# Input products of three FFNs as seven block products a chunk (Strassen's scheme), in one inference step on one core

**Profiler page.** The page is one execution under the profiler, slowest core; times in us unless marked ns, Lnnn a source line. Parts: engine busy times, 40 slices in busy tenths (PEclk is TensorE's granted clock), DMA queues, the critical chain, the costliest instruction groups (busy, mean ns, idle before and its releaser), DMA issues.

```text
span 2608.5 us, 48344 instructions
## 1 busy us (share of the span) xinstructions
PE 2510.4 (96%) x19836; PEld 2362.8 (91%) x19836; DVE 1285.4 (49%) x1788; ACT 745.5 (29%) x1104; POOL 751.4 (29%) x439
## 2 busy tenths in 40 slices
PE   8999999997699999999999999999979999999999
PEld 8999999763467999999999999999978689999999
DVE  5333355767753533334533334677658752433333
ACT  3222132221243212222312222322657431222222
POOL 3311341243002433033433033300662214331130
PEclk9999999997589999999999999999989869999999
DMA  4223223345032222222222322423341012222322
GB/s 157 92 90 113 94 86 114 113 129 182 1 109 103 81 97 76 101 81 76 102 96 71 108 81 69 146 84 129 153 178 51 25 42 84 94 78 85 111 73 90
DMA packets 61004, 250.58 MB, mean 96 GB/s; under 512 B 9376, under 2 KB 25888, under 8 KB 41056
## 3 DMA queue, kind: packets, MB, share of 16 engines
q1 hardware_dynamic: 56672, 223.94, 24.7%
q0 software_dynamic: 4224, 25.17, 2.9%
HBM read 233.58 MB, written 15.49 MB: 95 GB/s over the span
## 4 chain that ended last, share of the span: by engine, by line
PE 89%; DVE 4%; POOL 3%; issue 3%; ACT 1%; DMA 0%; DVEq 0%; POOLq 0%; ACTq 0%
PE acc L598 47%; PE acc L628 22%; PE acc L753 4%; PE acc L1054 1%; PE acc L2001 1%; PE acc L2072 1%; POOL xT L2466 1%; PE acc L1075 1%; PE acc L911 1%; PE acc L821 1%; PE acc L2048 1%; PE acc L1063 1%; PE acc L2041 1%; POOL wl L2457 1%; PE acc L1043 1%
## 5 line engine op out<-in xcount | busy, mean ns | idle before, releaser
L598 PE MATMUL acc<-xh,wh 128*128 128x268 f32 (+1 forms) x3344 | 685.7, 286 | 20.0 <-DVE xl L410 16.2
L598 PE MATMUL acc<-xl,wh 128*128 128x268 f32 (+1 forms) x3344 | 685.6, 286 | 0.0
L598 PE MATMUL acc<-xh,wl 128*128 128x268 f32 (+1 forms) x3344 | 683.3, 285 | 0.0
L598 PEld LDWEIGHTS acc<-xh,wh 128*128 128x128 f32 x3344 | 521.2, 189 | 21.1 <-issue 16.1
L401 DVE TENSOR_TENSOR wl<-raw,wh 128x2048 fp32r<-128x2048 f32 x185 | 429.4, 2321 | 203.8 <-ACT wh L342 203.7
L598 PEld LDWEIGHTS acc<-xh,wl 128*128 128x128 f32 x3344 | 522.0, 189 | 0.0
L598 PEld LDWEIGHTS acc<-xl,wh 128*128 128x128 f32 x3344 | 521.3, 189 | 0.0
L342 ACT ACTIVATE wh<-raw 128x2048 fp32r<-128x2048 f32 x194 | 370.4, 1909 | 509.5 <-PE acc L628 412.4
L553 POOL TENSOR_TENSOR gh<-scr,ones 128x536 f32 (+1 forms) x88 | 94.6, 1076 | 950.1 <-DVE scr L430 950.1
L423 DVE TENSOR_TENSOR scr<-acc,rstd 128x536 f32<-128x536 f32 (+1 forms) x88 | 62.7, 713 | 514.4 <-PE acc L598 514.3
L628 PE MATMUL acc<-gh,wh 128*128 128x268 f32 (+1 forms) x1408 | 287.7, 286 | 0.9 <-POOL gl L554 0.9
(11 more groups left out here) (425 smaller groups left out, 2996.4 us busy)
## 6 DMA issues: line engine op xcount, KB each, us to landing
raw<-in_w_ffn_in SPq DMA_DIRECT2D x88, 1024.0 KB, 4.8
raw<-in_w_ffn_out SPq DMA_DIRECT2D x32, 768.0 KB, 4.3
raw<-in_w_ssd_in SPq DMA_DIRECT2D x21, 1024.0 KB, 4.8
raw<-in_w_ffn_out SPq DMA_DIRECT2D x32, 640.0 KB, 3.9
raw<-in_w_attn_in SPq DMA_DIRECT2D x9, 1024.0 KB, 4.9
kic<-in_kpages SPq DMA_DIRECT2D x64, 128.0 KB, 2.8
xT<-in_state_ssm SPq DMA_DIRECT2D x8, 1024.0 KB, 6.8
out_hs<-xT SPq DMA_DIRECT2D x8, 1024.0 KB, 5.0
```

What stands on the lines that cost most here:

```text
L598: mm = nc.tensor.matmul(acc[:, slot * 4 + 2 * t + h, 0:(N - lo) // 2], w[:, slot, c:c + P], x[:, kt, half_of(lo, h)], start=(kt == 0 and w ...
```

**Starting point.**

- time, median of 3 runs: 2654.77 us (2654.63 to 2655.89)
- span of the profiled execution, first to last instruction: 2608.5 us
- the profiled execution's own time: not given by the page
- PE busy: 2510.4 us, 96% of the span, 19836 matmuls
- DVE busy: 1285.4 us, 49%
- ACT busy: 745.5 us, 29%
- POOL busy: 751.4 us, 29%
- mean granted PE clock: 0.956

**Task.**

```python
def rms_norm(x, g):
    xf = x.astype(jnp.float32)
    y = xf * lax.rsqrt(jnp.mean(xf * xf, axis=-1, keepdims=True) + EPS)
    return (y * g.astype(jnp.float32)).astype(x.dtype)

def swiglu_ffn(x, g, w_in, w_out):
    h = rms_norm(x, g) @ w_in
    a, b = jnp.split(h, 2, axis=-1)
    return (jax.nn.silu(a) * b) @ w_out
...
        xp = xp + 0.5 * swiglu_ffn(xp, norm_ffn_a[i], w_ffn_a_in[i], w_ffn_a_out[i])
...
        xp = xp + 0.5 * swiglu_ffn(xp, norm_ffn_b[i], w_ffn_b_in[i], w_ffn_b_out[i])
```

**Patch.** In FFNs f = 1, 2 and 3 (the second to fourth) the first four chunks of `in{f}0` stay as they were. The 18 others (8 in the first group, 10 in the second) are treated as a product of 2 by 2 blocks: K in two halves of 512 features, the chunk's 256 columns of weights in the gate's 128 and b's 128, the tokens in two halves of 268 (260 for f = 3). Strassen's scheme (in Winograd's form) needs seven block products where eight were made, of sums of blocks: weights A11, A12, A22, S1 to S4, and seven combinations of x: B11, B22, B21, DIF, SUM, T3, T4. A block product (`times`) is 4 x 3 = 12 matmuls of 268 columns that add up in one bank; product numbers 1 to 7 run as 1, 6 (of the next chunk), 4, 3, 5, 7, 2.

The combinations of x are made once for an FFN, during its four plain chunks, in four rounds of DVE, ACT and DVE (`x_mix`, `x_high`, `x_low`); x is scaled by 1/rms in them, so the blocked chunks' results need no scaling. For each blocked chunk DVE makes four sums of weight blocks, ACT casts six pieces, DVE makes six low parts, and five output steps of DVE put the products together (`add_u`, `add_v`, `out_12`, `out_22`, `out_21`), with ACT's copy of product 1 (`keep_p`). The product of SiLU and b, and the low part of the hidden tile, are POOL's; its high part is ACT's. Buffers are laid over others, and some semaphores are shared; the order of the other stages stays.

```diff
+PLAIN = 4
...
+EARLY = {1: 0, 7: 1, 5: 2, 6: 3}
+LATE = {2: 0, 4: 1, 3: 2}
+B11, B22, B21, DIF, SUM, T3, T4 = range(7)
+MOVING = {1: B11, 2: B21, 3: B22, 4: T4, 5: DIF, 6: SUM, 7: T3}
...
+    def pe_blocked(pe, f, g):
...
+        def times(n, number, out, start, done):
+
+            s, c0 = (e, EARLY[number] * QUAD) if number in EARLY else (1 - e, LATE[number] * QUAD)
+            m0 = MOVING[number] * hc
+            for i in range(4):
+                if g == 0 and number == 1 and n - 1 not in BLOCKED:
+                    pe.wait_ge(low_part, x_count(f, i))
+                c = c0 + i * P
+                for w, low in ((wh, 0), (wh, 1), (wl, 0)):
+                    mm = nc.tensor.matmul(acc[:, bank(n, out), 0:hc], w[:, s, c:c + P], x_part(f, low, i)[:, m0:m0 + hc],
+                                          start=(start and i == 0 and w is wh and not low), stop=(i == 3 and w is wl),
+                                          skip_group_check=True)
+            mm.then_inc(done, 1)
...
+            pe.wait_ge(epilogue_done, n + 1)
+            pe.wait_ge(low_part, part(n, 3))
+            times(n, 5, 2, True, product)
+            pe.wait_ge(parts_out, out_count(n, 1))
+            times(n, 7, 1, False, product)
+            pe.wait_ge(p_kept, q + 1)
+            pe.wait_ge(low_part, part(n, 4))
+            times(n, 2, 0, False, product)
+            if n + 1 in BLOCKED:
+                first_two(n + 1)
+            pe.wait_ge(parts_out, out_count(n, 2))
+            pe.wait_ge(low_part, part(n, 5))
+            times(n, 4, 1, False, product)
+            pe.wait_ge(parts_out, out_count(n, 3))
+            pe.wait_ge(wl_ready, n + 1)
+            times(n, 3, 2, False, chunk_done)
...
+        def x_high(i):
+
+            act.wait_ge(mixed_ready, x_mixed_count(f, i))
+            if i == 0 and f == 1:
+                act.wait_ge(kv_out_done, 48)
+            nc.scalar.activation(x_part(f, 0, i)[:, 0:7 * hc], mixed[:, hc:8 * hc], ACT.Copy).then_inc(high_part, 1)
...
+        for n in range(n0, last + 1):
+            high_s4(n)
+            if n < last:
+                high_a11(n + 1)
+            else:
+                act.wait_ge(product, PRODUCT[n, 7])
+                act_round(act, last + 1, 0, 0)
+            if n > n0:
+                silu_12(n - 1)
+            if n < last:
+                high_s2(n + 1)
+                high_s31(n + 1)
+            silu_11(n)
+            if n > n0:
+                high_hidden(n - 1)
+            if n < last:
+                keep_p(n + 1)
+                high_a12(n + 1)
+                high_a22(n + 1)
+        silu_12(last)
+        high_hidden(last)
...
+        def x_mix(i):
+
+            if i:
+                dve.wait_ge(low_part, x_count(f, i - 1))
+            for half in range(2):
+                t = i + 4 * half
+                ins = nc.vector.scalar_tensor_tensor(slot_of(2 * half, 2), xT[:, t, lo:N], gains[:, k, t:t + 1], rstd[:, lo:N],
+                                                     ALU.mult, ALU.mult)
+                chain.link(ins) if half else ins.then_inc(dve_side, 1)
+            chain.link(nc.vector.tensor_tensor(slot_of(4, 4).rearrange("p (a s n) -> p s a n", a=2, s=2)[:, 0],
+                                    slot_of(1, 2).rearrange("p (a n) -> p a n", a=2),
+                                    slot_of(0).unsqueeze(1).broadcast_to([P, 2, hc]), ALU.subtract))
+            chain.link(nc.vector.scalar_tensor_tensor(slot_of(5), slot_of(4), -1.0, slot_of(2), ALU.mult, ALU.subtract))
+            nc.vector.scalar_tensor_tensor(slot_of(7), slot_of(5), -1.0, slot_of(3), ALU.mult, ALU.subtract).then_inc(mixed_ready, 1)
+
+        def x_low(i):
+
+            dve.wait_ge(high_part, x_count(f, i))
+            nc.vector.tensor_tensor(x_part(f, 1, i)[:, 0:7 * hc], slot_of(1, 7), x_part(f, 0, i)[:, 0:7 * hc].bitcast(F32),
+                                    ALU.subtract).then_inc(low_part, 1)
...
+        def add_u(n):
+
+            q = BLOCKED[n]
+            dve.wait_ge(product, PRODUCT[n, 6])
+            dve.wait_ge(p_kept, q + 1)
+            dve.wait_ge(hid_ready, gb + tile_of(f, g, n) - 1)
+            nc.vector.tensor_tensor(silu_a[:, n % 2, half_of(lo, 0)], acc[:, bank(n, 1), 0:hc], p_of(n), ALU.add).then_inc(parts_out, 1)
...
+        def weights_ahead(n):
+
+            sums_31(n)
+            low_a11(n)
+            sum_2(n)
+            low_s2(n)
+            low_s31(n)
+            sum_4(n)
+
+        if g == 0:
+            dve_rest(dve, base + 1, 0, 0)
+            dve_rstd(dve, chain, k)
+            out(0)
+            x_mix(0)
+            x_low(0)
+            join(0)
+            dve_rest(dve, base + 2, 0, 0)
+            x_mix(1)
+            x_low(1)
+            out(1)
+            join(1)
+            dve_rest(dve, base + 3, 0, 0)
+            x_mix(2)
+            x_low(2)
+            out(2)
+            x_mix(3)
+            x_low(3)
+            join(2)
+            weights_ahead(n0)
+            out(3)
+            join(3)
+        else:
+            dve_residual(dve, f"out{f}0", 0.5, ahead=False, before_last=lambda: weights_ahead(n0))
+        low_a12(n0)
+        for n in range(n0, last + 1):
+            add_u(n)
+            if n > n0:
+                out_12(n - 1)
+            low_a22(n)
+            if n < last:
+                sums_31(n + 1)
+                low_a11(n + 1)
+                sum_2(n + 1)
+            add_v(n)
+            if n < last:
+                low_s2(n + 1)
+            out_22(n)
+            low_s4(n)
+            if n < last:
+                low_s31(n + 1)
+                sum_4(n + 1)
+                low_a12(n + 1)
+            else:
+                dve_rest(dve, last + 1, 0, 0)
+            out_21(n)
+        out_12(last)
...
+            if n in BLOCKED:
+                q = BLOCKED[n]
+                pool.wait_ge(a_read, q + 1)
+                pool.wait_ge(parts_out, out_count(n, 4))
+                pool.wait_ge(silu_ready, gb + j + 1)
+                nc.gpsimd.tensor_tensor(hid[:, slot, lo:N], hid[:, slot, lo:N], silu_a[:, slot, lo:N], ALU.mult).then_inc(hid_ready, 1)
+                pool.wait_ge(gh_ready, q + 1)
+            else:
+                pool.wait_ge(hid_ready, gb + j + 1)
+                chain.link(nc.gpsimd.tensor_tensor(h, hid[:, slot, lo:N], ones[:, 0:1].broadcast_to([P, N - lo]), ALU.mult))
+            nc.gpsimd.tensor_tensor(l, hid[:, slot, lo:N], h.bitcast(F32), ALU.subtract).then_inc(g_ready, 1)
```

More of the change, by code:

```diff
@@ L449, in dve_residual_low, with dve_residual @@
         dve_low(dve, k, DT - 1)
-    def dve_residual(dve, section, scale, tiles=1, ahead=True):
+    def dve_residual(dve, section, scale, tiles=1, ahead=True, before_last=None):
         base, count = BASE[section], COUNT[section]
@@ L642, in ffn_norm_k, with x_count, x_mixed_count, f_of @@
         return NORM[f"ffn{f}"]
+    def x_count(f, i):
+        return sum(1 for n in BLOCKED if n < BASE[f"in{f}0"]) * 5 + 4 * (f - 1) + i + 1
+    def x_mixed_count(f, i):
+        return sum(1 for n in BLOCKED if n < BASE[f"in{f}0"]) * 4 + 4 * (f - 1) + i + 1
+    def f_of(n):
+        return 1 if n < BASE["in20"] else 2 if n < BASE["in30"] else 3
+    def part(n, which):
+        return 5 * BLOCKED[n] + 4 * f_of(n) + which
+    def mixed_count(n, which):
+        return 4 * BLOCKED[n] + 4 * f_of(n) + which
@@ new lines, in out_count, with strassen_of, tile_of, early @@
+    def out_count(n, which):
+        return 4 * BLOCKED[n] + which
+    def strassen_of(f, g):
+        base = BASE[f"in{f}{g}"]
+        return [n for n in range(base, base + COUNT[f"in{f}{g}"]) if n in BLOCKED]
+    def tile_of(f, g, n):
+        return n - BASE[f"in{f}{g}"]
+    def early(f, g):
+        return strassen_of(f, g)[0] % 2
+    def half_count(f):
+        return (N - (META if f == 3 else 0)) // 2
+    def quads(n):
+        return raw[:, n % 2].rearrange("p (k i t c) -> p t k i c", k=2, i=4, t=2)
@@ new lines, in quad, with bank, sp_blocked @@
+    def quad(ap, b, count=1):
+        return ap[:, b * QUAD:(b + count) * QUAD].rearrange("p (i c) -> p i c", c=P)
+    def bank(n, which):
+        return 4 * (n % 2) + which
+    def sp_blocked(sp, f, g):
+        base = BASE[f"in{f}{g}"]
+        for j in range(COUNT[f"in{f}{g}"]):
+            n = base + j
+            if n - 2 in BLOCKED:
+                sp.wait_ge(low_part, part(n - 2, 5))
+            else:
+                sp.wait_ge(wl_ready, n - 1)
+            sp.dma_start(raw[:, n % 2], I["w_ffn_in"][f, sum(GROUPS[:g]) + j]).then_inc(w_loaded[n % 2], 16)
@@ L2570, in _ @@
                             (f"out{f}{g}", I[f"w_ffn_out{g}"][f], kts * P, 0)):
+                        if f and section.startswith("in"):
+                            sp_blocked(sp, f, g)
+                            continue
                         if f or page >= 14:
@@ L2682, in _ @@
                 for g in range(2):
-                    pool_ffn_in(pool, chain, f, g)
+                    if f:
```

(3 more changed lines are left out.)

311 lines of the change are left out of this document (286 added, 25 removed).

**Estimate beforehand.** PE, busy for 96% of the span, bounds the kernel before; DVE becomes what a changed chunk waits for. -79.0 + 39.5 + 46 + 6 = +12.5 us gives 2667 us; own range 2648 to 2686, wide range 2608 to 2702.

**Outcome.** The kernel needs nearly the same time, 0.39% more.

| | before | after |
|---|---|---|
| median of 5 runs each | 2655.8 us (2654.63 to 2657.76) | 2665.55 us (2663.82 to 2666.41) |
| ratio, 95% interval | | 1.0039 (1.0027 to 1.0052) |
| matmuls | 19836 | 19188 |

A forecast was written before the change was run, and what follows sets the result against it.

The forecast's parts named there:

- Products removed: Blocked chunks of three FFNs: 84 products a chunk instead of 96 on PE, -79.0 us.
- rival 4: Block products themselves slower, twelve into one bank in a row or at half clock: 2680 to 2720 us, chance 0.06.
- DVE's pace: Blocked chunks: DVE needs 11.2 us against PE's 10.34 (11.15 against 10.05 in FFN 4), +39.5 us.
- the count of 14: Blocked chunks: 14 of 18 in an FFN run at DVE's pace.
- The start: Four plain chunks of each FFN: DVE's mixing of x makes PE late by 15 us, 16 in FFN 4; +46 us.
- Behind a section: Output sections: ACT casts the second output chunk's weights later, some 2 us an FFN, +6 us.
- the bounds given for pace and ramp: Blocked chunks' pace 10.34 to 12.9 us; ramp at each FFN's start 10 to 19 us.
- the 1 to 2 us that were kept in the range: First block products after PE's idle wait run at half clock, 1 to 2 us an FFN.
- Rival 1: Blocked chunks: POOL's share costs nothing, PE stays the bound; 2612 us, faster, chance 0.20.
- Rival 2: FFN starts: the x mixing is hidden as well as POOL's share; 2576 us, chance 0.04.
- rival 3: DVE's instructions of several waits start without overlap: pace 11.9 us and more, 2696 us and up, chance 0.12.
- The dearer case: FFN start, by the skill's warning of PE-idle gaps: whole ramp at half clock, about 5 us dearer.

The follow-up runs named there:

- e1: Changed kernel with POOL's product of SiLU and b cut to one column in the 54 blocked chunks; 2627.4 us.
- e6b: Changed kernel where, in FFN 3 alone, DVE mixes x and makes its low part on one column, ACT's casts staying whole; 2649.08 us.
- e6: Changed kernel with a third POOL instruction of the same size and operands, its result overwritten, in each of the 54 blocked chunks; 2738.21 us.
- e4: Changed kernel with both POOL instructions of a blocked chunk, the product and its low part, made by DVE instead; 2643.0 us.
- e2: Changed kernel with FFN starts reordered: DVE works during ACT's casts of mixed x, and ACT rounds weights ahead of the first cast; 2647.06 us.
- e8: Changed kernel with blocked chunks' POOL work on DVE, section-end SiLU ahead of next weights' rounding on ACT, and casts of mixed x covered; 2607.07 us.

**Why the prediction was right, and where its terms were off.**

The forecast was 2667 us and slower; 2665.55 us were measured. Its terms, each against what the runs show for it:

- **Products removed, -79.0 us.** Where PE is the bound (e1), ten chunks of `in21` take 103.79 us instead of 118.36, and of `in31` 100.47 instead of 114.85: 1.46 us a chunk on 36 and 1.44 on 18, -78.4 us. Twelve products in a row in one bank cost nothing visible, which is the end of rival 4.
- **DVE's pace, +39.5 us: the mechanism was right, the size was not.** Measured: 11.04 us a chunk instead of 11.2 (10.92 instead of 11.15 in FFN 4). The round trip to ACT leaves 0.35 us instead of 0.44, and two lockouts are 2.3 instead of 2.4. PE's own chunk was taken as 10.34 and is 10.39. Small errors on both sides of a difference add up: 0.65 us of excess instead of 0.86. e1 takes 8.7 us from the input sections of FFN 2 and of FFN 3 each, and 11.5 from FFN 4's: 29 us. Divided by the excess that is 13.4 chunks in FFN 3, so the count of 14 held.
- **The start, +46 us.** The list was worked out at 46.3 us and measured 46.5; e6b gives back 15.3 us in FFN 3, where 15 were forecast; for FFN 2 and FFN 4 the 15.3 is carried over. The place was partly wrong: the sum let PE run through the four plain chunks and then wait 12 us. PE waited 7.17 us there and 0.85 and 2.29 before, since the plain chunks' own low parts of weights stand in the same queue behind the rounds. What comes before can't come after, so the sum stayed. The clock shifts it too: behind the 2.29 us the granted clock was 0.50, the 1.2 GHz level, for part of the fourth plain chunk (1363.84 to 1367.80: 0.58 on average), which made the wait behind that chunk shorter; in FFN 2 of the same execution it is 8.72 us.
- **Behind a section, +6 us.** e1 takes 2.5, 2.5 and 2.8 us from the output sections of the three FFNs, 7.8 us.
- **What no term held:** `in20` of before, less 8 x 1.46 us of products, plus 3.7 us of pace, would be 135.0 us; e6b, without the mixing, has 136.49, 1.5 more. About 1 us of it is in e6b's trace: PE waits 0.80 us (at 1378.72) and 0.19 us (at 1380.62) for low parts of weights early in the first blocked chunk, and as long in e1, so that e1's difference doesn't hold it. Where the rest lies is open. -78.4 + 29 + 46 + 7.8 are 4.4 us; with three times the 1.5 us, seen in FFN 3 alone, they are 9, and 9.75 were measured.

So the sum was nearer than its terms: +39.5 was 10 us too much, and some 7 us stood nowhere or too low. The sign was earned by the mechanism; that the sum came within 3 us of the measured difference is luck. Two sums on record are off without weight for that: DVE's own list adds up to 8.33 us, not 8.35, and the bounds given for pace and ramp make some 2642 to 2691 us, where the forecast's own range has 2648 to 2686.

Rival 1 (POOL's share costs nothing) had 2612 us. e6 refutes it, as a POOL instruction that nobody needs costs 1.13 us a chunk; but its condition was well put, since e1, in which DVE's list falls under PE's 10.39 us, has PE as the bound. The Trainium skill's "SBUF — State Buffer", Who interferes with whom, says that a VectorE instruction with two SBUF inputs contends with a GpSimd instruction that reads SBUF, the holder having the ports for its whole instruction; the rows agree, with 1.16 us for each. That instructions with one SBUF input run beside POOL, the part on which rival 1 stood, the rows at the start of FFN 3's blocked chunks bear out:

```profile
1390.73 1.46 POOL L1198 TENSOR_TENSOR gq<-scr,ones 128x536 fp32r<-128x536 f32 x1 [6.78 <-DVE scr L1006]
```

```profile
1390.57 0.69 DVE L1054 TENSOR_TENSOR wl<-raw,wh 128x512 fp32r<-128x512 f32 x1
1391.29 0.44 DVE L1098 TENSOR_TENSOR scr<-acc,sq 128x268 f32<-128x268 f32 x1
1391.64 1.10 DVE L1054 TENSOR_TENSOR wl<-raw,wh 128x512 fp32r<-128x512 f32 x1
```

POOL gets in when the first low part ends; the output step, whose other input is in PSUM, takes 0.44 us as ever, and the low part behind it is late by 1.10 - 0.68 = 0.42 us instead of 1.16. At the end of that section two output steps (1475.65 and 1475.99) take 0.43 us each beside POOL's product (1473.89, 3.04 us, of which it waits until DVE's line 452 ends at 1475.73). So rival 1 failed by the order and not by this rule: in the steady chunk POOL's two instructions always came in among low parts and sums. An order that has them meet output steps was not tried. Rival 2 falls with e6b, rival 3 with DVE's starts 0.60 us apart in a chunk.

The clock: behind the gap of 7.17 us the granted clock was 0.50, the 1.2 GHz level, and 11 products took 2.39 us, 0.22 each, as in the earlier trace rows.

```profile
1384.60:1387.00 2.40, 2.39 (x11) 2.40 (x12) 1.45 (x3) 1.58 (x2) 0.00 (x0) 0.50 0.00 0
1387.00:1391.60 4.60, 3.97 (x27) 3.75 (x26) 4.46 (x7) 2.36 (x5) 0.87 (x1) 0.85 0.00 0
```

From 1384.61 to 1388.59 18 products start, in 3.98 us where 18 x 0.123 would be 2.2: 1.8 us, the 1 to 2 us that were kept in the range. They cost no time of their own here: PE's next wait, 0.81 us, is for DVE's line 1098, which stands behind an unbroken row of DVE instructions (rows at 1390.57 and 1391.29). The dearer case, the whole ramp at half clock, did not come: from 1388.59 on the products stand 0.12 us apart again.

**What to carry to other kernels.**

Before work is moved off a saturated engine, lay out what the move adds to the engine that feeds it, instruction by instruction, and count in the instructions of another engine that lock it out: here DVE went from 39% busy (50.24 of 130 us) to 97% (53.23 of 55), and a POOL instruction cost it as much as two of its own. Where DVE sets the pace, work that costs DVE 0.63 us is cheaper on DVE than on POOL if POOL's lockout is 1.16 us, however idle POOL is; but in an in-order queue it needs its inputs early, as e4 shows, where one SiLU in the wrong place cost 14.5 us. And a stage that prepares the new scheme needs cover of its own: look for the waits of the preparing engine (here 1.84 us four times) and put the work of the old scheme into them.

**What was not expected of the hardware.**

A waiting POOL instruction got in behind the DVE instruction that was under way, ahead of others that had long been queued: every time in the rows above, and in e6 behind two in a row (lines 1054 and 1043, 1.84 and 1.83 us). The half clock did not follow the length of a gap: behind 3.37 us (e2) it was there at once, 9 products in 2.07 us; behind 3.35 us in the same place of e8 the first products ran at the full clock (the seventh starts 0.81 us after the first), and the half clock came behind them. In the 4.63 us of the two rows 25 products start (two that lie across the boundary are counted in both rows); 24 distances of 0.123 us would be 3.0 us, so the gap's second price is some 1.7 us.

```profile
1359.37:1361.40 2.03, 2.03 (x13) 1.97 (x13) 1.19 (x2) 1.50 (x2) 0.00 (x0) 0.74 0.00 0
1361.40:1364.00 2.60, 2.60 (x14) 2.60 (x14) 2.49 (x4) 0.08 (x1) 0.00 (x0) 0.55 0.00 0
```

```profile
1373.33:1375.40 2.07, 2.07 (x9) 2.07 (x10) 1.19 (x2) 1.54 (x2) 0.00 (x0) 0.50 0.00 0
```
